# Reordering VectorE and ScalarE around two gate phases and attention, with the residual add on GpSimd

**Trace summary.** The page is one execution under the profiler, slowest core; times in us unless marked ns, Lnnn a source line. Parts: engine busy times, 40 slices in busy tenths (PEclk is TensorE's granted clock), DMA queues, the critical chain, the costliest instruction groups (busy, mean ns, idle before and its releaser), DMA issues.

```text
span 1528.2 us, 23055 instructions
## 1 busy us (share of the span) xinstructions
PE 1464.2 (96%) x7942; PEld 1284.1 (84%) x7942; DVE 1211.9 (79%) x1448; ACT 1007.7 (66%) x1271; POOL 34.9 (2%) x62
## 2 busy tenths in 40 slices
PE   6999999997979899999999999999999999999985
PEld 5999999997968788888888888888888888888774
DVE  6645455457784689989999999999989999998886
ACT  5423333355674677877877877787787777787772
POOL 2000000000000000000000000000000000000000
PEclk9999999998999999999999999999999999999998
DMA  9343344434321699999999999999999999999921
GB/s 345 139 166 137 143 160 142 161 136 169 125 91 56 223 377 385 358 398 385 353 401 381 374 389 378 372 389 378 373 385 381 387 378 374 379 372 397 374 109 35
DMA packets 66819, 437.59 MB, mean 286 GB/s; under 512 B 8483, under 2 KB 12195, under 8 KB 15696
## 3 DMA queue, kind: packets, MB, share of 16 engines
q1 hardware_dynamic: 63584, 426.77, 72.4%
q0 software_dynamic: 2768, 9.89, 2.5%
q10 hardware_dynamic: 416, 0.26, 0.1%
HBM read 428.11 MB, written 8.77 MB: 286 GB/s over the span
## 4 chain that ended last, share of the span: by engine, by line
PE 88%; DVE 5%; ACT 2%; issue 1%; DVEq 0%; POOL 0%; ACTq 0%
PE PS L688 85%; PE PS L1018 2%; DVE s_Sl L1091 1%; DVE s_rstd L1100 1%; PE PS L983 0%; DVE s_G L1255 0%; ACT s_G L528 0%; DVE s_G L1258 0%; ACT s_Sh L419 0%; PE PS L908 0%; DVE s_Al L1104 0%; DVE s_xT L1259 0%; DVE s_hT L1125 0%; DVE s_st L1314 0%; PE PS L1043 0%
## 5 line engine op out<-in xcount | busy, mean ns | idle before, releaser
L1091 DVE TENSOR_TENSOR s_Sl<-s_raw,s_Sh 128x1024 fp32r<-128x1024 f32 x798 | 938.9, 1221 | 139.2 <-ACT s_Sh L419 136.4
L419 ACT ACTIVATE s_Sh<-s_raw 128x1024 fp32r<-128x1024 f32 x798 | 800.0, 1053 | 224.0 <-PE PS L688 223.2
L688 PE MATMUL PS<-s_Sh,s_Ah 128*128 128x512 f32 x1344 | 529.5, 394 | 1.2 <-DVE s_Al L1096 1.2
L688 PE MATMUL PS<-s_Sh,s_Al 128*128 128x512 f32 x1344 | 523.8, 390 | 0.0
L688 PE MATMUL PS<-s_Sl,s_Ah 128*128 128x512 f32 x1344 | 523.2, 389 | 0.0
L688 PE MATMUL PS<-s_Ah,s_Sh 128*128 128x320 f32 x1008 | 318.9, 316 | 19.6 <-DVE s_G L1255 9.3
L688 PE MATMUL PS<-s_Al,s_Sh 128*128 128x320 f32 x1008 | 315.5, 313 | 0.0
L688 PE MATMUL PS<-s_Ah,s_Sl 128*128 128x320 f32 x1008 | 315.4, 313 | 0.0
L688 PEld LDWEIGHTS PS<-s_Sh,s_Al 128*128 128x128 f32 x1344 | 252.2, 188 | 53.1
L688 PEld LDWEIGHTS PS<-s_Sh,s_Ah 128*128 128x128 f32 x1344 | 252.4, 188 | 52.1 <-issue 1.4
L688 PEld LDWEIGHTS PS<-s_Sl,s_Ah 128*128 128x128 f32 x1344 | 252.6, 188 | 50.5
(11 more groups left out here) (189 smaller groups left out, 582.2 us busy)
## 6 DMA issues: line engine op xcount, KB each, us to landing
s_raw<-in_w_moe SPq DMA_DIRECT2D x336, 1024.0 KB, 6.2
s_raw<-in_w_trunk SPq DMA_DIRECT2D x63, 1024.0 KB, 4.8
y_dram<-s_G POOLq DMA_DIRECT2D x3, 512.0 KB, 4.0
s_xT<-in_xT SPq DMA_DIRECT2D x2, 640.0 KB, 11.9
out_yT<-s_hT SPq DMA_DIRECT2D x4, 320.0 KB, 2.4
s_G<-in_x_rows SPq DMA_DIRECT2D x2, 512.0 KB, 5.7
rows_dram<-s_G SPq DMA_DIRECT2D x2, 512.0 KB, 2.8
s_G<-y_dram SPq DMA_DIRECT2D x2, 512.0 KB, 8.5
```

The source lines that it names most:

```text
L419: nc.scalar.activation(Sh[:, q % NSPL, o:o + UNIT // 2], raw[:, q % NRAW, o:o + UNIT // 2], ACT.Copy).then_inc(hi_ready, 1)
L688: return nc.tensor.matmul(out, w, m, start=start, stop=stop, **kw)
L1091: last = nc.vector.tensor_tensor(Sl[:, q % NSPL, o:o + UNIT // 2], raw[:, q % NRAW, o:o + UNIT // 2], Sh[:, q % NSPL, o:o + UNIT // 2].bit ...
```

**Timings so far.**

| what | value |
|---|---|
| median of 3 runs | 1527.67 us (1527.2 to 1529.04) |
| profiled execution | 1529.96 us, span 1528.2 us |
| mean granted TensorE clock | 0.984 |
| TensorE matmul busy | 1464.2 us, 96% |
| VectorE busy | 1211.9 us, 79% |
| ScalarE busy | 1007.7 us, 66% |
| GpSimd busy | 34.9 us, 2%, 62 instructions |
| chain that ended last | TensorE 88%, VectorE 5%, ScalarE 2% |
| granted clock in the 10th of 40 slices (344 to 382 us) | 8 tenths |
| granted clock in the first and the last slice | 9 and 8 tenths |

**Reference program.**

```python
for i in range(DEPTH):                       # 2 layers
    h = rmsnorm(x, g_mix[i])
    if i == 0:
        x = x + pool_mixer(h, ...)           # causal pooling
    else:
        q = h @ w_q + b_q                    # 16 heads of 64
        x = x + window_attention(q, kk, vv, sinks) @ w_o
    h = rmsnorm(x, g_ffn[i])
    x = x + (swiglu(h, w1, w3, w2) if i == 0 else moe(h, ...))   # moe: top 2 of 8 experts
    e_ple = p[i] @ w_ple_proj[i]             # per-layer embedding, 256 -> 1024
    gate = sigmoid(rmsnorm(x, g_ple[i]) @ w_ple_gate[i])
    x = x + gate * e_ple                     # the gate phase
    if i == 0:
        kv_in = rmsnorm(x, g_kv)
        kk, vv = kv_in @ w_k + b_k, kv_in @ w_v + b_v
return rmsnorm(x, g_final)
```

**Change tried.** In both gate phases VectorE scales chunk c before it multiplies chunk c-1, and GpSimd, which had no part in it, adds the product to `xT`. The weight splits of ScalarE and VectorE move to other places in the same phases, and so do loads of ScalarE's function tables. The key and value units use banks 0 to 3 and start after four scaled chunks; the query units use banks 4 to 7, and the transposed values go through banks 0 and 1. In attention the first `probabilities` come ahead of the last query, and the split of the third output unit moves behind the loop. At the end of the experts one `lo` moves behind `low_g`, and TensorE waits for the halves of the low part one at a time. In the first dense stage `norm(1)` goes ahead of the last chunk, and one weight split ahead of the first gate.

```diff
 POS = {s: 2 * n for n, s in enumerate(SEQ)}
-QBANK = (0, 2, 6, 4)
+QBANK = (4, 6, 4, 6)
 PVBANK = (7, 4)
...
 EBANK = (4, 5, 6, 0, 2, 3, 5, 6)
-STATB = {1: 7, 2: 7, 3: 2, 4: 7, 5: 7, 6: 7}
+STATB = {1: 7, 2: 7, 3: 7, 4: 7, 5: 7, 6: 7}
 assert POS["d", 0] == KC
...
             "y_ready", "y_summed", "y_back", "yT_done", "y_added", "stepped"))
+        gtm_ready = sem("gtm_ready")
         PT_ready, yh_ready, yl_ready, scat_done, gate_ready, gpart_ready = (sem(n) for n in (
...
+            def gated_sum(layer):
+                for c in range(KC):
+                    pool.wait_ge(gtm_ready, KC * layer + c + 1)
+                    pool.tensor_tensor(xT[:, c, :], xT[:, c, :], gtm[:, c % 2, :], ALU.add).then_inc(x_ready, 1)
+
+            gated_sum(0)
             pool.wait_ge(gate_ready, 1)
...
                                         compute_op=ALU.add).then_inc(y_summed, 16)
+            gated_sum(1)
...
-            def six_units(i):
-                for j in range(6):
+            def six_units(i, j0=0):
+                for j in range(j0, 6):
                     if j % 2 == 0:
...
-            six_units(0)
+            hi(Q_UP + NSPL)
+            silu(0, 0)
+            six_units(0, 1)
             with act.Fori(1, 4) as i:
...
                         embedding(0, q, c)
-                table(ACT.Sqrt)
                 if ahead:
...
                 squares(k, 0, KC)
+                table(ACT.Sqrt)
                 if ahead:
...
                 root(k)
-                for u in range(4):
-                    for c in (2 * u, 2 * u + 1):
-                        act.wait_ge(gsc_ready, KC * layer + c + 1)
-                        nc.scalar.activation(sig[:, c % 2, :], sig[:, c % 2, :], ACT.Sigmoid).then_inc(sig_ready, 1)
-                    if u == 3:
-                        table(ACT.Sqrt)
-                    if layer and u:
-                        squares(k + 1, 2 * u - 2, 2 * u)
-                    if ahead and u in (1, 2):
-                        high_g(3, G_KV, 3, 2 * u - 2, min(2 * u, 3))
-                        hi(q + 4 + u, r)
+                for c in range(KC):
+                    act.wait_ge(gsc_ready, KC * layer + c + 1)
+                    nc.scalar.activation(sig[:, c % 2, :], sig[:, c % 2, :], ACT.Sigmoid).then_inc(sig_ready, 1)
+                    if ahead and c in (3, 5):
+                        hi(q + 5 + (c - 3) // 2, r)
+                    if ahead and c >= 5:
+                        high_g(3, G_KV, 3, c - 5, c - 4)
+                    if layer and c >= 2:
+                        squares(k + 1, c - 2, c - 1)
                 if layer:
                     squares(k + 1, KC - 2, KC)
+                    table(ACT.Sqrt)
                     root(k + 1)
...
             squares(3, 0, KC)
+            table(ACT.Sqrt)
             hi(Q_GATE + 6)
...
                     nc.scalar.activation(qT[:, c, :], hT[:, 4 + 2 * (u % 2) + c % 2, :], ACT.Identity, bias=vec[:, B_Q, c:c + 1]).then_inc(q_ready, 1)
-                hi(Q_Q + u + 3)
+                if u < 3:
+                    hi(Q_Q + u + 3)
...
             high_o(KC - 1)
+            hi(Q_O + 2)
             table(ACT.Sqrt)
...
                 for k in range(KC):
+                    if s == 1 and k == KC - 1:
+                        norm(1)
                     pe.wait_ge(hl_ready, KC * s + k + 1)
...
             chunk_by_chunk(Q_UP, (0, 2), 1)
-            norm(1)
             for j in range(2, 6):
...
                         dense(PS[:, c, 0:T], wh, wl, f, Ah3, Al3, (hl_ready, KC * s)).then_inc(unit_done if f else half_done, 1)
-                pe.wait_ge(gsc_ready, KC * (layer + 1))
                 if layer:
+                    pe.wait_ge(gsc_ready, KC * 2)
                     norm(k + 1)
...
-            chunk_by_chunk(Q_K, (4, 6), 3, kv_left)
+            pe.wait_ge(gsc_ready, 4)
+            chunk_by_chunk(Q_K, (0, 2), 3, kv_left)
+            pe.wait_ge(gsc_ready, KC)
             norm(3)
...
                     pe.wait_ge(std_ready, 4)
-                if u == 2:
-                    pe.wait_ge(kvs_ready, 2)
+                if u >= 2:
+                    pe.wait_ge(qs_ready, u - 1)
                 wh, wl = unit(Q_Q + u, KC)
...
                             o = 256 * (t % 2) + P * a
-                            last = nc.tensor.transpose(PS[0:n, 4 + t // 2, o:o + P], vT[:, a, P * t:P * t + n], ident[:, :])
+                            last = nc.tensor.transpose(PS[0:n, t // 2, o:o + P], vT[:, a, P * t:P * t + n], ident[:, :])
                     last.then_inc(vt_done, 1)
...
                     pe.wait_ge(p_ready, 2 * j + n + 1)
+                    if j == 0:
+                        pe.wait_ge(qs_ready, n + 3)
                     if j:
...
             pe.wait_ge(PT_ready, 1)
-            pe.wait_ge(yl_ready, 2)
+            pe.wait_ge(yl_ready, 1)
             pe.wait_ge(y_added, KC)
             for c in range(KC):
+                if c == KC // 2:
+                    pe.wait_ge(yl_ready, 2)
                 o = slice(P * c, P * c + P)
...
-            def six_units(i, at):
-                for j in range(6):
+            def six_units(i, at, j0=0):
+                for j in range(j0, 6):
                     if j % 2:
...
-            six_units(0, lambda b: view(G, 2 * T * b, 2 * T, 2))
+            lo(Q_UP + NSPL)
+            gate_scaled(0, 0)
+            six_units(0, j0=1, at=lambda b: view(G, 2 * T * b, 2 * T, 2))
             with v.Fori(1, 4) as i:
...
                 norm(k)
-                lo(q + 4, r)
-                for c in range(KC):
-                    if c % 2:
-                        v.wait_ge(unit_done, r * NRAW + (q + 2 + c // 2))
-                    else:
-                        v.wait_ge(half_done, 12 * layer + c // 2 + 1)
-                    nc.vector.tensor_tensor(sig[:, c % 2, :], PS[:, c, 0:T], rstd[:, :], ALU.mult).then_inc(gsc_ready, 1)
-                    v.wait_ge(eple_ready, KC * layer + ORDS[layer].index(c) + 1)
-                    v.wait_ge(sig_ready, KC * layer + c + 1)
-                    link(nc.vector.tensor_tensor(gtm[:, c % 2, :], sig[:, c % 2, :], ep3s[layer][:, c, :], ALU.mult))
-                    nc.vector.tensor_tensor(xT[:, c, :], xT[:, c, :], gtm[:, c % 2, :], ALU.add).then_inc(x_ready, 1)
-                    if ahead:
-                        if 4 <= c <= 6:
-                            low_g(3, G_KV, c - 4)
-                        if c in (4, 5):
-                            lo(q + 1 + c, r)
-                    elif c % 2 and c > 1:
-                        for d in (c - 3, c - 2):
-                            if d:
-                                added(k + 1, d)
+                for c in range(KC + 1):
+                    if c < KC:
+                        if c % 2:
+                            v.wait_ge(unit_done, r * NRAW + (q + 2 + c // 2))
+                        else:
+                            v.wait_ge(half_done, 12 * layer + c // 2 + 1)
+                        if c >= 2:
+                            v.wait_ge(gtm_ready, KC * layer + c - 1)
+                        nc.vector.tensor_tensor(sig[:, c % 2, :], PS[:, c, 0:T], rstd[:, :], ALU.mult).then_inc(gsc_ready, 1)
+                    if c:
+                        d = c - 1
+                        v.wait_ge(eple_ready, KC * layer + ORDS[layer].index(d) + 1)
+                        v.wait_ge(sig_ready, KC * layer + d + 1)
+                        if d >= 2:
+                            v.wait_ge(x_ready, KC * k + d - 1)
+                        nc.vector.tensor_tensor(gtm[:, d % 2, :], sig[:, d % 2, :], ep3s[layer][:, d, :], ALU.mult).then_inc(gtm_ready, 1)
+                    if c == 2:
+                        lo(q + 4, r)
+                    if ahead and c in (4, 6):
+                        lo(q + 5 + (c - 4) // 2, r)
+                    if ahead and c >= 6:
+                        low_g(3, G_KV, c - 6)
+                    if layer and c >= 4:
+                        added(k + 1, c - 3)
...
             for a in range(2):
-                nc.vector.tensor_tensor(hT[:, 2 * a:2 * a + 2, :], PS[:, 4 + 2 * a:6 + 2 * a, 0:T], rstd2, ALU.mult).then_inc(kvs_ready, 1)
+                nc.vector.tensor_tensor(hT[:, 2 * a:2 * a + 2, :], PS[:, 2 * a:2 * a + 2, 0:T], rstd2, ALU.mult).then_inc(kvs_ready, 1)
             lo(Q_K + 3)
-            lo(Q_V + 3)
-            v.wait_ge(ph_ready, 2)
-            low(view(Al, PA[1], 2 * T), pT[:, :], view(Ah, PA[1], 2 * T), pl_ready)
+            def low_p1():
+                v.wait_ge(ph_ready, 2)
+                low(view(Al, PA[1], 2 * T), pT[:, :], view(Ah, PA[1], 2 * T), pl_ready)
...
             query_scaled(0)
+            lo(Q_V + 3)
+            low_p1()
             lo(Q_Q + 3)
             query_scaled(1)
-            v.wait_ge(qs_ready, 2)
+            v.wait_ge(vt_done, 1)
+            nc.vector.tensor_copy(vv[:, 0:2, :], PS[:, 0, :].rearrange("p (t n) -> p t n", t=2)).then_inc(v_ready, 1)
```

(15 more changed lines are left out.)

**Forecast.** TensorE was taken to bound the kernel, with 88% of the span on it, so only its stops could be won. The sum 9.3 + 3 + 5.5 + 2 + 4.4 = 24 us gave 1504 us, range 1497 to 1513 us.

**Outcome.** New time over old: 0.9847, so faster.

The changed kernel takes 1504.64 us (median of 4 runs, 1502.86 to 1508.32) against 1528.36 us before (4 runs, 1527.2 to 1530.05). The ratio is 0.9847, 95% interval 0.9826 to 0.9868.

A forecast was written before the change was run, and what follows sets the result against it.

The forecast's parts named there:

- First gate phase, 9.3 us of stop and 3 us of clock predicted: TensorE's stop ahead of the key unit: the whole 9.3 us goes, plus 3 us from a higher granted clock.
- The 3 us for the clock: First gate phase: 3 us more gain, because TensorE's granted clock is 0.8 in the page's slice that holds the stop.
- The add goes to GpSimd, and VectorE needs about 1 us a chunk: First gate phase: next scale fills the sigmoid stop, GpSimd adds; VectorE goes from about 2.1 to about 1 us a chunk.
- GpSimd's add assumed at 1 us: Gate phases: add of 128x320, priced by no row, assumed 1 us; at 2 us some 3 us of gain are lost.
- The way to slower, an add of 6 us: Both gate phases paced by GpSimd's adds, kernel about 1555 us; chance of slower by over 0.2% put at 0.03.
- Attention, 5.5 us: Longest wait on first probabilities is 6.1 us; a weight split ahead of them moves behind the loop, saving 5.5 us.
- Behind the last expert, 2 us: A weight split of two halves of 1.22 us ahead of the first residual add moves away, saving 2 us.
- The last norm, 4.4 us: Last norm's wait of 8.4 us for the last chunk falls to about 4 us with VectorE keeping pace, saving 4.4 us.
- The start, counted at nothing: Moves at the kernel's start were given no gain in the sum.

**Why the time was right, and which steps were not.**

The kernel became 24 us faster because TensorE, which bounds it, stands still for less time at five places and keeps its clock behind the stop of the first gate phase, while VectorE's busy time hardly changed (1211.9 to 1209.1 us). The largest is the first gate phase: VectorE scales the next chunk while ScalarE takes the sigmoid of the last one, and TensorE's stop ahead of the key unit fell from 9.3 to 1.8 us. With the chunks serial again and all else as changed, the stop was 7.1 us and the kernel took 1511.53 us against 1504.64. About as much comes from attention: with one weight split and the last query's scale back ahead of the first probabilities it took 1511.21 us. Serial chunks with the adds on VectorE cost 9.5 us, this split and scale 6.6, and the moves at the start and behind the last expert put back 4.7, each taken back by itself. That is 20.8 of the 23.7 us; the rest (places of weight splits in the gate phases, table loads, banks) was not taken apart.

- **First gate phase, 9.3 us of stop and 3 us of clock predicted: 10.1 us measured.** This is the term that was too large. The step that failed is that the key unit (the first weights of the key and value projections), on banks that are free after four chunks, would lose its whole stop. It also needs its weights split and its first operand's low part, and VectorE had those ready only 1.8 us after TensorE was. With the key unit made to wait for all eight chunks its start moved by 0.3 us, and the kernel took 1505.41 us; VectorE's pace, not the banks, set the start. The 3 us for the clock came out near, though only the clock of 0.8 in one slice was given for them and no sum: behind the stop of 9.3 us the granted clock was 0.50 for 4.5 us and 18 fewer matmuls went through in some 8.4 us, worth about 2.7 us; behind 1.8 us it stayed at 1.00.
- **"The add goes to GpSimd, and VectorE needs about 1 us a chunk": wrong about what the add's move is worth.** VectorE did need 0.98 us from scale to scale where no weight split lay between, against 1.33 with the add on it; with a split between it needed 4.09 against 3.59. With the adds back on VectorE and the overlap kept the kernel took 1502.13 us (1501.36 to 1502.57) against 1504.64 (1502.86 to 1508.32); it was not slower. Beside GpSimd's adds VectorE's weight split took 3.04 us instead of 2.36 and its multiply 0.80 instead of 0.49, so VectorE lost about what the adds of 0.49 had cost it. Its scale, which reads one operand from PSUM, took 0.49 us beside an add too. The page "SBUF — State Buffer" of the Trainium skill, section "Who interferes with whom", says that a VectorE instruction with two SBUF inputs contends with a GpSimd instruction that reads SBUF, and one with at most one SBUF input, outside the modes that use two ports, doesn't. The trace agrees: multiply (0.80 us for 0.49) and split (3.04 for 2.36) read two SBUF operands, the scale (0.49) one. The page "Perfetto Trace Analysis" of the Trainium skill, section "Optimizing Scalar/DVE Operations", warns that moving work between these two engines may not help; with 1502.13 against 1504.64 us it did not.
- **GpSimd's add assumed at 1 us: near, 1.2 on the mean of sixteen.** It took 0.88 us where it began beside a scale, 1.04 to 1.12 at the end of both phases, and 1.8 beside a split. What the prediction put at nothing is that the add makes VectorE's own instructions longer. The way to slower, an add of 6 us, was far off.
- **Attention, 5.5 us: 6.2 measured.** The stretch from the key and value norm to the first softmax's reciprocal fell from 36.76 to 30.54 us, and went back to 36.77 with the one split and the last query's scale put back ahead of the first probabilities.
- **Behind the last expert, 2 us: 1.9 measured** (5.03 to 3.16 us).
- **The last norm, 4.4 us: 3.6 measured.** The overlap or GpSimd's add, either alone, accounts for 2.0 of them, as the wait of 4.8 us stayed at 4.5 and 4.6 with one of the two taken back and grew to 6.8 without both.
- **The start, counted at nothing: about 2.4 us in the two profiles.** The step that failed is that it was not looked at: TensorE stood still there for 2.1 us for a weight split that came behind a reciprocal, a scale and ScalarE's first gate, and the reciprocal itself waited for a sum that TensorE made behind its last chunk. With both put back, and the moves behind the last expert too, the kernel took 1509.35 us. The profiles scatter by 2.6 us ahead of this place (VectorE's last sum of squares there began at 40.08 to 42.68 us), but these two reached it within 0.04 us of each other, so the 2.4 us are hardly scatter. In the medians of the timed runs that is not shown.

So the sum of 24 us came out at 24.9 between the spans because a gate phase that was 2.2 us too large met a start that was 2.4 us too small. That the total was met so closely is in part luck.

**What to carry to other kernels.**

Where one engine waits for another inside each chunk, try the overlap of neighbouring chunks before moving work to a third engine: here the overlap was worth 6.9 us, and GpSimd's adds nothing on top of it. Before an elementwise step goes from VectorE to GpSimd, look at what VectorE runs at that moment, and count the instructions with two SBUF operands, or the add beside them, as slower. A weight split that is needed much later belongs behind the first result that TensorE waits for, as the 6.6 us of attention show.

**What the runs showed of the hardware that was not expected.**

An add of 128x320 on GpSimd and a weight split on VectorE made each other longer: 0.88 to 1.80 us and 2.36 to 3.04 us. The multiply that began at 358.28 us ended at 359.08, 0.35 us behind the end of the add that ran until 358.73, as if it had stood until the add was done. In the pairs of the changed kernel's first gate phase it is the one that began later that grew: the add that began 0.16 us behind a split took 1.80 us, and the split's second half 1.90 us while its first took about 1.2. A subtract for a low part that began 0.15 us ahead of an add kept its 0.54 us, and that add took 1.12.

Ahead of the key unit the granted clock stayed at 1.00 behind stops of TensorE of 1.35 us (adds on VectorE) and 1.8 us (the changed kernel). It was 0.59 in the 4 us from 366 us on behind a stop of 2.1 us (key unit waiting for eight chunks), and 0.50 behind stops of 7.1 us (serial chunks) and 9.3 us (before). These are single profiles, and the length of the stop alone doesn't tell: behind the stop of 2.1 us in the first dense stage before the change (54.7 to 56.8 us) the granted clock was 1.00 up to 60 us.
